# All tiles of x asked for first, each next one turned inside the first projection, masks waited for where they are read

**Profile.** The page is one execution under the profiler, slowest core; times in us unless marked ns, Lnnn a source line. Parts: engine busy times, 40 slices in busy tenths (PEclk is TensorE's granted clock), DMA queues, the critical chain, the costliest instruction groups (busy, mean ns, idle before and its releaser), DMA issues.

```text
span 3016.6 us, 65284 instructions
## 1 busy us (share of the span) xinstructions
PE 2783.2 (92%) x26993; PEld 1636.9 (54%) x26997; DVE 1133.1 (38%) x2743; ACT 749.6 (25%) x1575; POOL 330.3 (11%) x588
## 2 busy tenths in 40 slices
PE   7999999999889999998999999869999699999991
PEld 4444655444654456545666666534665466666660
DVE  2572653572654245453211221263443422112213
ACT  1111531111542156511111111142663111111111
POOL 2000530000530000011100010030000100100101
PEclk9999999999999999998999999989999799999996
DMA  7212653212643100048999999851001799999993
GB/s 240 84 56 84 226 158 96 83 56 84 230 163 127 56 29 2 16 163 316 401 401 397 404 402 399 334 190 43 2 2 43 300 389 404 399 396 403 403 367 108
DMA packets 155725, 637.70 MB, mean 211 GB/s; under 512 B 19776, under 2 KB 24384, under 8 KB 139184
## 3 DMA queue, kind: packets, MB, share of 16 engines
q1 hardware_dynamic: 114624, 517.59, 44.5%
q0 software_dynamic: 40944, 117.96, 11.6%
HBM read 583.48 MB, written 52.00 MB: 211 GB/s over the span
## 4 chain that ended last, share of the span: by engine, by line
PE 48%; DMA 2%; DVE 2%; issue 1%; ACT 1%; POOLq 0%; POOL 0%; DVEq 0%; ACTq 0%
PE SC L1199 15%; PE SC L1209 8%; PE PJ L1232 7%; PE PJ L1240 4%; PE PJ L1150 3%; PE TR L1185 2%; PE SC L1042 2%; PE PJ L1065 2%; PE TR L1055 2%; PE PJ L982 2%; PE TR L1219 1%; DMA XT<-h_rows,SMI 1%; DMA XS<-x_rows 1%; DVE PR L137 1%; DMA h_rows<-G 0%
## 5 line engine op out<-in xcount | busy, mean ns | idle before, releaser
L1002 PE MATMUL PJ<-WR,XT 128*128 128x512 f32 (+2 forms) x1152 | 474.1, 568 | 0.7 <-issue 0.7
L137 ACT ACTIVATE PT<-TR 128x512 f32<-128x512 f32 (+3 forms) x384 | 178.0, 494 | 904.9 <-PE TR L1219 735.2
L1002 PEld LDWEIGHTS PJ<-WR,XT 128*128 128x128 f32 x1152 | 216.1, 191 | 239.4 <-issue 214.3
L137 DVE TENSOR_TENSOR PR<-G 128x384 f32<-128x384 f32 x64 | 35.7, 558 | 737.5 <-ACT G L137 737.0
L982 PE MATMUL PJ<-WR,XT 128*128 128x512 f32 x576 | 256.6, 602 | 2.1 <-ACT XT L137 1.4
L137 DVE COPY XT<-PJ 32x256 f32<-32x256 f32 (+1 forms) x384 | 195.9, 510 | 143.9 <-PE PJ L1232 113.9
L1199 PE MATMUL SC<-WR,XT 128*64 128x256 f32 x2112 | 243.0, 383 | 0.0
L137 DVE TENSOR_REDUCE SM<-SC 128x1 f32<-128x768 f32 (+6 forms) x208 | 173.6, 835 | 169.4 <-PE SC L1042 162.5
L1150 PE MATMUL PJ<-WR,XT 128*128 128x512 f32 x512 | 227.2, 596 | 2.3 <-issue 2.3
L1199 PE MATMUL SC<-QK,XT 128*64 128x256 f32 x1984 | 226.2, 381 | 0.0
L1042 PE MATMUL SC<-QK 64*128 64x512 f32 (+7 forms) x512 | 188.6, 533 | 10.8 <-ACT PR L137 10.8
(11 more groups left out here) (208 smaller groups left out, 3143.2 us busy)
## 6 DMA issues: line engine op xcount, KB each, us to landing
WR<-in_w_gate_dram SPq DMA_DIRECT2D x34, 2048.0 KB, 9.1
QK<-in_w_down_dram SPq DMA_DIRECT2D x34, 2048.0 KB, 15.3
WR<-in_w_up_dram SPq DMA_DIRECT2D x32, 2048.0 KB, 13.8
QK<-in_w_up_dram SPq DMA_DIRECT2D x32, 2048.0 KB, 13.8
QK<-in_w_gate_dram SPq DMA_DIRECT2D x30, 2048.0 KB, 9.1
WR<-in_w_down_dram SPq DMA_DIRECT2D x30, 2048.0 KB, 15.5
WR<-in_w_ada_dram SPq DMA_DIRECT2D x24, 2048.0 KB, 8.0
WR<-in_w_in_dram SPq DMA_DIRECT2D x14, 2048.0 KB, 7.9
```

Source lines behind the costliest of these rows:

```text
L137: return lambda *a, **k: Signal(make(*a, **k), self)
L1002: m = mm(bank[:, 0:n], XT1[:, c, s.t * P:(s.t + 1) * P], w[:, c, 0:n], start=c == 0, stop=c == DC - 1)
```

**Timings so far.**

| | before |
|---|---|
| time, median of 3 (us) | 3023.37 |
| range of the 3 (us) | 3021.78 to 3028.12 |
| the profiled execution's own time (us) | 3018.33 |
| its span in the profile (us) | 3016.6 |
| TensorE busy | 2783.2 us, 92% |
| VectorE busy | 1133.1 us, 38% |
| ScalarE busy | 749.6 us, 25% |
| mean granted clock | 0.963 |

**Reference program.**

```python
def first_block(x, w_in, b_f, lam_q1, ..., ln_g, ln_b):
    for l in range(DEPTH):                       # 2
        x = hybrid_layer(x, w_in[l], b_f[l], lam_q1[l], ...)
    return x
...
def reference(x, w_in, b_f, ..., g_final_2):
    x = first_block(x, w_in, ...)      # layer 0 starts with x @ w_in[0]; x is 512 x 1024, float32
    return second_block(x, c_2, ctx_2, ...)   # two layers: attention, 32 experts
```

**Change tried.** The order of the start.

All four tiles of x are asked for right behind the constants with the identity, tiles 0 and 1 into XS and tiles 2 and 3 into PR. Only tile 0 is turned ahead of the projections; tile t+1 is turned between the fourth and the fifth of the eight accumulating products of `idx_q` on tile t, and ScalarE copies it out after the step `layer1`. TensorE waits for the identity and the tile at the start, and for the masks only in the step `forget`. The other constants, the small weights of layer 0, and c are asked for behind x. silu(c) moves on ScalarE behind the exponential of lambda. The zeros for y and the first two loads for the modulation move to the step of the first `ada`. The remaining edits, left out below, are bookkeeping of steps.

```diff
--- before.py
+++ after.py
@@ -253,8 +253,11 @@
     ctx_fins, xt_ready = [], {}
-    for t in range(XT_TILES):
-        xt_ready[t] = add("open", t=t, fin=take("fin")[0], tr=take("tr", 2)).tr[-1]
+
+    def open_tile(t):
+        xt_ready[t] = add("open", t=t, tr=take("tr", 2)).tr[-1]
+
+    open_tile(0)
     for l in range(DEPTH):
@@ -264,8 +267,12 @@
         pending = []
         def project(name, t, w, l=l):
-            s = add("project", l=l, name=name, t=t, w=w, last=(t == XT_TILES - 1), pj=take("pj")[0], turns=[])
-            s.ready = xt_ready[t] if name == "idx_q" else None
+            ready = xt_ready[t] if name == "idx_q" else None
+            tr = take("tr", 2) if l == 0 and name == "idx_q" and t + 1 < XT_TILES else None
+            s = add("project", l=l, name=name, t=t, w=w, last=(t == XT_TILES - 1), pj=take("pj")[0], turns=[], inner=tr)
+            s.ready = ready
+            if tr:
+                xt_ready[t + 1] = tr[-1]
             return s
         def turn_staged(s):
...
@@ -539,10 +545,6 @@
             s.f.turned = s.tr[-1]
         if s.kind == "qkv" and s.inner:
             s.inner[0].turned = s.inner[1][-1]
-        if s.kind == "open":
-            s.turned = s.tr
-        if s.kind == "open":
-            s.turned = s.tr[-1]
     gates = norms = qn = kn = fused = scaled = 0
     ada_dmas = [0, 0]
     bc_dmas = {}
@@ -591,13 +593,14 @@
     return fins, turned_by
-FINISHING = ("open", "wout", "norm0", "wo", "combine")
+FINISHING = ("wout", "norm0", "wo", "combine")
 def build(nc, ins, out, until=99, debug=None):
     steps, units, totals = make_plan(until)
     fins, turned_by = finish_plan(steps)
     by_fin = {s.fin: s for s in fins}
+    second_open = next(s.inner[-1] for s in steps if s.kind == "project" and s.inner)
     ctx = ExitStack()
     with ctx:
@@ -749,8 +752,9 @@
         lam_in, lam_exp = sem("lam_in"), sem("lam_exp")
         gate_raw, gate_ready = sem("gate_raw"), sem("gate_ready")
         sub_in, sub_out, sub_done = sem("sub_in"), sem("sub_out"), sem("sub_done")
-        consts_loaded, kb_ready = sem("consts_loaded"), sem("kb_ready")
+        ident_loaded, consts_loaded, kb_ready = sem("ident_loaded"), sem("consts_loaded"), sem("kb_ready")
         zeros_ready, yd_zeroed = sem("zeros_ready"), sem("yd_zeroed")
+        opened = [sem(f"opened{t}") for t in range(XT_TILES)]
         pool_done, gather_started = sem("pool_done"), sem("gather_started")
         layer_loaded, rope2_loaded, router_loaded = sem("layer_loaded"), sem("rope2_loaded"), sem("router_loaded")
         c_loaded, c_silu = sem("c_loaded"), sem("c_silu")
@@ -985,12 +989,14 @@
             def unit_tile(u):
                 return slot_tile(u.slot).rearrange("p (c n) -> p c n", c=DC)
-            pe.wait_ge(consts_loaded, 16 * 4)
-            pe.wait_ge(kb_ready, 1)
+            def turn_open(t, tr):
+                pe.wait_ge(opened[t], 16)
+                turn_rows((XS if t < 2 else PR)[:, (t % 2) * D:(t % 2 + 1) * D], tr)
+
+            pe.wait_ge(ident_loaded, 16)
             for s in steps:
                 if s.kind == "open":
-                    pe.wait_ge(xs_loaded[s.fin % 2], 16 * s.load)
-                    turn_rows(XS[:, (s.fin % 2) * D:(s.fin % 2 + 1) * D], s.tr)
+                    turn_open(s.t, s.tr)
                 elif s.kind == "project":
                     w_ready(pe, s.w)
                     if s.ready is not None:
@@ -999,6 +1005,8 @@
                     bank = pj_slot(s.pj)
                     w = unit_tile(s.w)
                     for c in range(DC):
+                        if c == DC // 2 and s.inner:
+                            turn_open(s.t + 1, s.inner)
                         m = mm(bank[:, 0:n], XT1[:, c, s.t * P:(s.t + 1) * P], w[:, c, 0:n], start=c == 0,
                                stop=c == DC - 1)
                     m.then_inc(pj_full, 1)
@@ -1012,6 +1020,7 @@
                     m.then_inc(tr_full, 1)
                 elif s.kind == "forget":
+                    pe.wait_ge(kb_ready, 1)
                     pe.wait_ge(logf_ready, s.l + 1)
                     bank = pj_slot(s.pj)
                     for t in range(XT_TILES):
@@ -1338,11 +1347,9 @@
                     if c % 4 == 3:
                         x.then_inc(tr_free, 1)
-            act.wait_ge(c_loaded, 32)
-            A(SCT, SCR, ACT.Silu).then_inc(c_silu, 1)
-            two_before = {}
             for s in steps:
-                act.wait_ge(*a.latest)
+                if a.latest is not None:
+                    act.wait_ge(*a.latest)
                 if s.kind == "open":
                     to_xt(s.t, s.tr)
                 elif s.kind == "fin_turn":
@@ -1359,6 +1366,9 @@
                 elif s.kind == "layer1":
                     act.wait_ge(lam_in, s.l + 1)
                     A(LAMS[:, 2:4], LAMS[:, 0:2], ACT.Exp).then_inc(lam_exp, 1)
+                    if s.l == 0:
+                        act.wait_ge(c_loaded, 32)
+                        A(SCT, SCR, ACT.Silu).then_inc(c_silu, 1)
                 elif s.kind == "stage_turn":
                     act.wait_ge(tr_full, s.tr[0] + 1)
                     t = s.s.t
@@ -1372,6 +1382,8 @@
                     A(FT[1], FT[0], ACT.Exp).then_inc(fox_exp, 1)
                     act.wait_ge(fox_one, s.l + 1)
                     A(FT[2], FT[1], ACT.Ln).then_inc(fox_ln, 1)
+                elif s.kind == "project" and s.inner:
+                    to_xt(s.t + 1, s.inner)
                 elif s.kind == "project" and s.name in ("gate0", "gate1"):
                     g = G1[:, s.t, 512 * (s.name == "gate1"):512 * (s.name == "gate1") + 512]
                     act.wait_ge(gate_raw, s.gate)
@@ -1607,7 +1619,8 @@
                 return TT(dst3, a3, b3, ALU.add)
-            dve.wait_ge(consts_loaded, 64)
+            dve.wait_ge(ident_loaded, 16)
+            dve.wait_ge(consts_loaded, 48)
             for dst, src in ((identB, identF), (aboveB, aboveF), (belowB, G[:, 0:P]), (beforeB, G[:, P:2 * P])):
                 tensor_copy(dst, src)
             memset(EPS[:, 0:1], EPS1)
@@ -2188,10 +2201,20 @@
                 return a.unsqueeze(0).to_broadcast([n, a.shape[-1]])
             x_in, ctx_in, out_rows = (a.rearrange("b s d -> (b s) d") for a in (ins["x"], ins["ctx_2"], out))
-            dma(KF[:, :], C[:, 0:4 * P]).then_inc(consts_loaded, 16)
+            dma(KF[:, :], C[:, 0:4 * P]).then_inc(ident_loaded, 16)
+            for t in range(XT_TILES):
+                dma((XS if t < 2 else PR)[:, (t % 2) * D:(t % 2 + 1) * D], x_in[t * P:(t + 1) * P, :]).then_inc(opened[t], 16)
             dma(G[:, 0:2 * P], C[:, CONST["below"][0]:CONST["before"][1]]).then_inc(consts_loaded, 16)
             dma(ROPE[:, :], const("rope1")).then_inc(consts_loaded, 16)
             dma(TABLES, C[:, CONST["tok"][0]:CONST["over"][1]]).then_inc(consts_loaded, 16)
+
+            def load_layer1(l):
+                for k, name in enumerate(("lam_q1", "lam_k1", "lam_q2", "lam_k2")):
+                    dma(LAMV[:, 64 * k:64 * k + 64], rows(ins[name][l])).then_inc(layer_loaded, 16)
+                dma(BFT, rows(ins["b_f"][l])).then_inc(layer_loaded, 16)
+                dma(GSUB[:, :], rows(ins["g_subln"][l])).then_inc(layer_loaded, 16)
+
+            load_layer1(0)
             with nc.allow_non_contiguous_dma(reason="conditioning vectors onto partitions, 8 KB"):
                 scr = SCR.rearrange("p (c r) -> p c r", r=2)
                 for r, a in enumerate((ins["c_2"][0], ins["c_ctx_2"])):
...
@@ -2289,14 +2312,7 @@
                     for q in range(4):
                         dma(quarter(q, o + P), rows(g[q * P:(q + 1) * P], 2)).then_inc(ada_loaded[k], 16)
-            def load_layer1(l):
-                for k, name in enumerate(("lam_q1", "lam_k1", "lam_q2", "lam_k2")):
-                    dma(LAMV[:, 64 * k:64 * k + 64], rows(ins[name][l])).then_inc(layer_loaded, 16)
-                dma(BFT, rows(ins["b_f"][l])).then_inc(layer_loaded, 16)
-                dma(GSUB[:, :], rows(ins["g_subln"][l])).then_inc(layer_loaded, 16)
-
             last_fin = None
-            zeroed = False
             for s in steps:
                 if s.kind == "combine":
                     if s.t == 0:
@@ -2313,14 +2329,15 @@
                     last_fin = s
                     if s.kind == "wout" and s.t == 0 and s.l == 0:
                         load_layer1(1)
-                elif s.kind == "layer1":
-                    if s.l == 0:
-                        load_layer1(0)
+                elif s.kind == "ada":
+                    if s.j == 0 and s.l == 0:
                         pool.wait_ge(zeros_ready, 1)
                         for b in range(MAX_OVER):
                             dma(YD[MAIN_SLOTS + b * P:MAIN_SLOTS + (b + 1) * P, :], BC[:, 0:D]).then_inc(yd_zeroed, 16)
-                elif s.kind == "ada":
-                    if s.j == 0:
+                        pool.wait_ge(tr_full, second_open + 1)
```

(10 more changed lines are left out.)

**Forecast.** Only the start changes, first product bound by its weight: 13.2 + 29.1 + 5.8 = 48.1 us; a stand of some 5 us, about 2 given back, ends the chunk near 51, 4.4 us earlier: 3019 us, between 3014.5 and 3024.5.

**Effect.** Run time stayed within half a per cent, down by 0.17%.

The kernel after takes 3017.03 us, the median of 20 runs (3010.26 to 3020.55), against 3021.72 us for the kernel before, also of 20 runs (3017.39 to 3028.12). The medians differ by 4.69 us; the ratio is 0.9983, with a 95% interval of 0.9977 to 0.9990. A ratio here is estimated from all runs of both kernels and need not be that of the two medians.

What follows compares the result with a forecast made beforehand.

Steps and rivals of the forecast that it cites:

- What bounds the first product: Start of the first projection: its 2 MB weight, issued at 0.87 us, lands 12.3 us later, at 13.2 us.
- The four projections: First chunk on TensorE: four projections of 7.28 us each (14.55 for two), 29.1 us in all.
- The new wait behind lambda: Tile 1's copy on ScalarE, behind lambda: copied near 27.5 us, so TensorE stands some 5 us from about 22.5.
- The inner turns: Tiles turned inside the first chunk: three of at most 1.9 us, 5.8 us; about 2 us given back.
- What the early start is worth: First projection, before at 25.97 us: starts at 13.2 us; what the start gives up should reach the end.
- From the chunk to the end: Behind the first chunk TensorE is busy nearly without a gap, so the chunk's 4.4 us gain should reach the end.

**Why the prediction came out right, and which steps of it missed.**

The main cause of the measured 4.69 us is that no tile of x waits for a free slot any more. In the kernel before, TensorE stood 4.85 us, until 22.03 us, for a tile that was asked for only when the first had been turned, and worked at a granted clock of 0.50 behind it. With that part nearly alone (four places asked for at once, x still behind the constants, all tiles turned ahead, masks waited for first) the first chunk of projections ended at 48.35 us in place of 55.40 us, and the kernel took 3013.64 us against 3021.04 us, a ratio of 0.9977 (0.9968 to 0.9986). The change as a whole ended that chunk at 52.00 us. By the traces, asking for x first and moving the wait for the masks bring 3.9 us more when all tiles are turned ahead (44.48 us), and turning inside the projections then takes 7.5 us back. These shares hold for this order of adding the parts: with the turns inside, x ahead of the constants made the chunk end 1.91 us later (52.00 in place of 50.09 us).

The prediction had the right way and very nearly the right size, and part of that is luck. The predicted 3019 us is 2.0 us from the measured 3017.03 us; 1.65 us of that is the time of the kernel before, 3023.37 us of three runs, 3021.72 us of twenty. The forecast difference of 4.4 us is near the measured 4.69 us, but it was forecast as the gain at the end of the first chunk, and that is 3.40 us. Inside the chunk the forecast was 37.9 us (13.2 to 51.1) and the trace has 38.96 us (13.04 to 52.00), as errors of opposite sign cancelled: the turns and the stand came out 2.5 us cheaper than forecast, and two slow groups that were not forecast cost 3.7 us.

- **What bounds the first product.** Predicted: its 2 MB weight, at 13.2 us. Measured: 13.04 us, ended by that load. x ahead of the constants did not delay it.
- **The four projections.** Predicted: 29.1 us, from the first two projections before, 14.55 us. Measured: 28.8 us, but by other terms. Sixteen warm records take 6.87 us, so 64 take 27.5 us, and three short turns of staged rows of 0.44 us each stand between them, which the sum left out. It came out right because the 14.55 us hold 0.65 us at the lower clock, which was counted twice.
- **The new wait behind lambda.** ScalarE copies tile 1 out only behind the exponential of lambda, and TensorE stands still until it has. Predicted: the last constants near 16 us, lambda near 23.5 us, tile 1 copied near 27.5 us, TensorE standing some 5 us from 22.5 us. Measured: 16.01 us, the exponential at 23.57 us, the copy ended at 26.41 us, a stand of 3.73 us from 22.84 us. What was too large was two table loads (ScalarE loads a table of values for a group of functions): there was one, of 1.28 us, for silu, and none between the load at 0.86 us and the exponential. With the copy of tile 1 put ahead of lambda the stand disappeared and the chunk ended at 47.50 us.
- **The inner turns** (tiles 1 to 3 turned inside the projections). Predicted: at most 1.9 us each, with about 2 us of the three given back at full rate. Measured: 0.87 us each, 2.6 us in all, so about 3 us of the 5.8 us are given back.
- **The slow groups.** This term is missing in the prediction, which charged the stand its own length alone and had no term for a slow start. (Warm products are those at the higher clock.) The eight records behind the stand took 5.37 us where warm ones take 3.60 us, at a granted clock of 0.50 for most of the stretch. The eight at the start took 5.49 us, as TensorE was at the lower level there too (shown below by the lengths of single products). Together 3.7 us were lost. They outweigh the stand's and the turns' errors: the chunk ended at 52.00 us and not near 51 us.
- **What the early start is worth.** The prediction took the gain to come from the first product at 13.2 us. With the turns inside the projections, starting early was not what paid: with x asked for behind the constants the first product came 3.14 us later and the chunk ended 1.91 us earlier.
- **From the chunk to the end.** The prediction passed on the whole gain. The chunk's gain is 3.40 us in the traces, the medians differ by 4.69 us. The 1.3 us between them are not settled: the interval of the ratio reaches from 3.0 to 6.9 us (0.0010 and 0.0023 of 3021.7 us), and single runs of one kernel differ by 10 us. What lies behind the chunk took between 2959.8 and 2964.8 us in the seven traces. For each of the six changed kernels the gain at the chunk's end lies inside the interval of its ratio, so the runs agree with a gain passed on whole, within the width of these intervals, 2 to 4 us either way.

The two levels behind the stand, 0.50 and 1.00, agree with the Trainium skill, "TensorE: Matmul & The Clock Gate", section "What's actually happening", which gives 1.2 GHz for an idle array and 2.4 GHz for a busy one. The table load of 1.28 us agrees with the Trainium skill, "ScalarE: Activation LUTs", section "What ACT_TABLE_LOAD costs". The same section of the Trainium skill puts a drain of 1.38 us on top, and here the function before it had ended at 23.77 us, the load began at 23.79 us and silu began at 25.09 us, so no such drain is seen. The measurement decides.

The end of the first chunk beside the times, for what each kernel does (before: ends at 55.40 us):

| kernel | first product of the chunk (us) | chunk ends (us) | ratio to before, 95% interval |
|---|---|---|---|
| the change | 13.04 | 52.00 | 0.9983 (0.9977 to 0.9990) |
| tile 1 copied out before lambda | 13.09 | 47.50 | 0.9964 (0.9950 to 0.9977) |
| all tiles turned ahead | 15.70 | 44.48 | 0.9964 (0.9952 to 0.9976) |
| masks waited for first | 19.73 | 53.70 | 0.9989 (0.9980 to 0.9998) |
| x behind the constants | 16.18 | 50.09 | 0.9984 (0.9974 to 0.9994) |
| four places nearly alone | 19.56 | 48.35 | 0.9977 (0.9968 to 0.9986) |

The kernel with the earliest first product has the latest end but one. The times alone do not separate all six, as several intervals overlap; the order inside the chunk is read from one trace of each. Not run was the change with two slots for the tiles of x in place of four, so what its other parts would bring without the four places is not shown.

**What to carry to other kernels.**

When a load waits for a slot, look first for a place that lies idle at that time; here that nearly alone ended the first chunk earlier than the whole change did (48.35 and 52.00 us; the intervals of the times overlap, 0.9968 to 0.9986 and 0.9977 to 0.9990). Work moved behind another engine's step takes over all the waits of that step: before moving it, follow that engine's queue in the trace, not only the data that the work needs. Work that fits under a wait for a weight is free there and costs its full length once it is moved into the stream behind it. Two tiles turned back to back ahead of the weight also took the slow start of TensorE upon themselves. And a stand costs more than its length: here 3.73 us of standing were followed by 1.8 us lost at the lower clock.

**What the runs showed of the hardware that was not expected.**

TensorE began each execution at its lower level, and the view of the clock does not say so. The first eight records of 128x512 took 5.49, 6.60, 6.16 and 6.09 us in the four kernels that turned one tile ahead of them, and 3.60 us warm. The granted clock reads 1.00 over 13.04 to 18.36 us in the changed kernel, but its trace holds no record of the clock ahead of 16.67 us, and the view gives 1.00 where there is no record. The lengths of single products tell the level. Those that start from 13.04 to 15.76 us, then those from 16.62 to 17.94 us, and then those from 26.56 to 29.8 us, most of them at a recorded clock of 0.50 (ns, least, median and most):

```profile
L1010 PE MATMUL PJ<-WR,XT x4: 1051/1061/1221, 13.0 to 15.8; 128*128 128x512 f32 x4
...
L1010 PE MATMUL PJ<-WR,XT x4: 592/592/627, 16.6 to 17.9; 128*128 128x512 f32 x4
...
L1010 PE MATMUL PJ<-WR,XT x5: 857/1057/1057, 26.6 to 29.8; 128*128 128x512 f32 x5
```

A product of the slow start is as long as one at 0.50, and the length falls where the first record of the clock, at 1.00, begins. The first record begins at 17.03 us in the kernel before, and at 16.67 (the change), 18.96 (tile 1 copied out before lambda), 12.63 (all tiles turned ahead), 24.75 (masks waited for first), 21.07 (x behind the constants) and 16.79 us (four places nearly alone). In the six changed kernels the work of TensorE turns fast there; in the kernel before it is the end of the last transpose ahead of the stand, which took 394 ns where the others took 421.

Where that point falls decides what the slow start costs. In the three kernels that turned two tiles with next to no pause between them, it fell near the end of the second tile. In the four that turned one tile and then waited for the weight or the copy, it fell inside the first group of products. The transposes had the same slow beginning: with all four tiles turned ahead, the third and the fourth tile took 1.09 and 1.06 us where a first tile took 1.94 us, with no projection between them, and the 32 records of the first two projections then took 13.90 us, which is warm throughout.
